# Feed-forward stage of an encoder layer: eight half-size block products replaced by seven (Winograd's form of Strassen), with PSUM banks read between products

## Chip, core and metric

One NeuronCore of one Trainium2 chip runs the whole layer as one program. The metric is the device time of one execution in microseconds (us). All data are float32. TensorE (PE in the profile) does the matrix products, VectorE (DVE) and ScalarE (ACT) the elementwise work, GpSimd (POOL) some of it, and SyncE (SP) issues most of the transfers.

## What is computed

The layer has four stages: input projection, two kinds of banded attention, output projection, and the feed-forward part. Only the last one is changed:

```
def conv_ffn(h, conv_state, w_gate_up, conv_w, conv_b, w_down):
    gate, up = jnp.split(jnp.einsum("bsd,df->bsf", h, w_gate_up), 2, axis=-1)
    ext = jnp.concatenate([conv_state.astype(gate.dtype), gate], axis=1)
    conv = conv_b
    for i in range(CONV_W):
        conv = conv + conv_w[i] * ext[:, i:i + t]
    y = jax.nn.silu(conv) * up
    return jnp.einsum("bsf,fd->bsd", y, w_down), ext[:, -(CONV_W - 1):]
```

There are 2112 tokens (2048 of a prompt and 64 of a sample), the model width is 1024, the feed-forward width 2816, and the convolution has three taps along the tokens. Its input is the normed residual stream, and its result is added to that stream.

## The kernel before

**Stages.** `project`, `attend`, `combine` and `ffn` run one after the other, with a barrier of all engines between them. Only `ffn` (line 1503 on) is touched, and the packing of `w_down` on the host (line 1879).

**Precision.** A float32 product is made from three faster ones. Each operand is split into a rounded part `hi` (ScalarE, a copy to the type fp32r) and a rest `lo` (VectorE or GpSimd, a subtraction). `dense` (line 74) then issues three matmuls for each 128x128 tile of the weights: hi·hi, hi·lo and lo·hi, all into the same PSUM bank. Every matmul is 128x128 weights by 128x352 tokens and brings its own weight load.

**Tiling.** The tokens are cut into 3 blocks of 704, and a block into two halves of 352 (`SUBS`). For a block, the 22 column tiles of the feed-forward width are taken in two parts of 11 (`PARTS`). A part first makes 11 pairs of gate and up tiles (`pair` on PE, with 8 tiles of depth each), and then 4 pairs of output tiles of the down projection with 11 tiles of depth, which are added into `acc` in SBUF. Each pair is four bank results: two weight tiles by two token halves, each as 24 or 33 matmuls. All loops but the ends are loops of the hardware (`Fori`).

**Who does what.** SP loads raw weights, one pair ahead (L1569). ScalarE splits off `w_hi` (L1673), copies the gate tile out of PSUM (L1690) and makes the SiLU (L1695). VectorE makes `w_lo` (L1731), the convolution (L1744, L1747, L1750), gate times up (L1780), the split of the product into `y_hi` and `y_lo` (L1783, L1785), and the additions into `acc` (L1793). The part of `h` for the next block is split during the current one, `h_hi` by ScalarE (L1682) and `h_lo` by GpSimd (L1604). GpSimd has nothing else to compute in this stage; its queue issues the loads of `h` and `acc` and the stores of the result. Each weight pair is split once per block and serves both token halves.

**Start and end.** The first `h` goes through `acc` (L1576), tile by tile. The three convolution taps and the bias come last in SP's queue (L1580), and only VectorE waits for them, after its first splits. At the end the output rows are stored one by one, then the two small convolution states (L1632, L1633).

Of the kernel before, what the change touches and what calls it, by code (L numbers as in the profile page):

```python
# [20 lines left out]
F32 = mybir.dt.float32  # L21
F32R = mybir.dt.float32r
# [4 lines left out]
P = 128  # L27
# [1472 lines left out]

def ffn(nc, h2T, x1T, w_gu, w_dn, conv, state, yT, gate_prompt, gate_sample):
# [4 lines left out]

    F_TILES = D_FF // P
    PARTS = 2  # L1510
    KF = F_TILES // PARTS
    DOWN = KD // 2
    PAIRS = KF + DOWN
    LAST = N_BLOCKS - 1
    CUT = SEQ - LAST * BLOCK
    H = 2
    with ExitStack() as ctx:
        m = Memory(nc, ctx, "ffn")
        h_raw = [m.sbuf(f"h_raw{i}", [P, BLOCK]) for i in range(2)]
        h_hi = m.sbuf("h_hi", [P, KD, BLOCK], F32R)  # L1520
        h_lo = m.sbuf("h_lo", [P, KD, BLOCK], F32R)
        y_hi = m.sbuf("y_hi", [P, KF, BLOCK], F32R)
        y_lo = m.sbuf("y_lo", [P, KF, BLOCK], F32R)
        acc = m.sbuf("acc", [P, KD, BLOCK])
        w_raw = [m.sbuf(f"w_raw{s}", [P, KF, P]) for s in range(2)]
        w_hi = [m.sbuf(f"w_hi{s}", [P, KF, P], F32R) for s in range(2)]
        w_lo = [m.sbuf(f"w_lo{s}", [P, KF, P], F32R) for s in range(2)]
        gate = m.sbuf("gate", [P, H + BLOCK])
        gate_s = m.sbuf("gate_s", [P, H + DEC])
        c1 = [m.sbuf(f"c1{j}", [P, SUB]) for j in range(SUBS)]  # L1530
        c2 = [m.sbuf(f"c2{j}", [P, SUB]) for j in range(SUBS)]
        silu = [m.sbuf(f"silu{j}", [P, SUB]) for j in range(SUBS)]
        y = [m.sbuf(f"y{j}", [P, SUB]) for j in range(SUBS)]
# [4 lines left out]
        z = [[m.psum(f"z{s}{i}", [P, 512]) for i in range(2)] for s in range(2)]  # L1538

        const_ld, acc_ld, y_st = m.sem("const_ld"), m.sem("acc_ld"), m.sem("y_st")  # L1540
        h_ld, w_ld = ([m.sem(f"{n}{i}") for i in range(2)] for n in ("h_ld", "w_ld"))
        w_hi_ok, w_lo_ok = ([m.sem(f"{n}{s}") for s in range(2)] for n in ("w_hi_ok", "w_lo_ok"))
        z_ok = [[m.sem(f"z_ok{s}{i}") for i in range(2)] for s in range(2)]
        z_free = [[m.sem(f"z_free{s}{i}") for i in range(2)] for s in range(2)]
        h0_ld = [m.sem(f"h0_ld{k}") for k in range(KD)]
        h_hi_ok, h_lo_ok, zero_ok = m.sem("h_hi_ok"), m.sem("h_lo_ok"), m.sem("zero_ok")
        p_lo_ok = m.sem("p_lo_ok")
# [6 lines left out]
        def loop(eng, n, count, body):  # L1554

            if n == 0:
                body(0)
            with eng.Fori(1 if n == 0 else 0, count) as i:
                body(i)
# [346 lines left out]
```

## Time and profile before

| what | value |
|---|---|
| time, median of 3 runs (lowest, highest) | 2816.32 us (2815.25, 2816.34) |
| profiled execution, first to last instruction | 2815.5 us |
| feed-forward stage, steady part of PE | 1295.9 to 2806.5 us |
| PE busy over the whole span | 94% |
| VectorE, ScalarE, GpSimd busy | 56%, 36%, 13% |
| share of the chain that ended last on the feed-forward matmuls | 53.7% |

The profile gives no time of its own for the profiled execution beside the span; the span lies 0.8 us under the median of the timed runs. Busy time counts an instruction from its start to its end, and an instruction that is held up inside the engine counts as busy. A matmul's recorded duration overlaps that of the next, so the rate of PE is read from the distance between starts.

### The profile page before, as it was taken

The numbers are of one execution on the slowest core, as the hardware profiler recorded it, in microseconds if no ns is written. First come the engines' busy times: TensorE is split into PE (matmuls) and PEld (weight loads), VectorE is DVE, ScalarE is ACT, GpSimd is POOL, SyncE is SP. The second block draws the span as 40 slices with busy tenths as digits, with TensorE's granted clock in tenths as the row PEclk, the third lists the DMA queues.
The fourth block names the chain that finished last, engine by engine and source line by source line (L and its number), as shares of the span: only waits on it lengthen the run. The fifth ranks groups of instructions, "written<-read, shape, count | busy, mean of one in ns | idle before, by whom it ended". The sixth has DMA issues, their size and how long they took to land.

```text
span 2815.5 us, 47774 instructions
## 1 busy us (share of the span) xinstructions
PE 2652.0 (94%) x17200; PEld 2610.1 (93%) x17200; DVE 1578.6 (56%) x2994; ACT 1017.1 (36%) x1882; POOL 370.2 (13%) x219
## 2 busy tenths in 40 slices
PE   6889899958999989986999999999999999999998
PEld 5889799948999988986999999999999999999998
DVE  5797886856767654545552553355245436534652
ACT  4635446447777753323221222122122212212220
POOL 3363620033222210000000001100000120000000
PEclk8989999979999998998999999999999999999999
DMA  4224233254434327545121222412111242221221
GB/s 171 80 83 148 73 111 101 88 120 106 104 75 103 78 75 254 181 173 202 67 81 54 70 72 94 164 67 79 63 67 67 97 157 67 73 69 61 68 85 68
DMA packets 166936, 282.80 MB, mean 100 GB/s; under 512 B 16940, under 2 KB 110220, under 8 KB 166732
## 3 DMA queue, kind: packets, MB, share of 16 engines
q1 hardware_dynamic: 159356, 257.44, 29.1%
q0 software_dynamic: 4848, 23.12, 2.3%
q10 hardware_dynamic: 2656, 1.26, 0.2%
q8 instruction: 44, 0.72, 0.1%
q14 instruction: 32, 0.26, 0.0%
HBM read 227.66 MB, written 55.69 MB: 101 GB/s over the span
## 4 chain that ended last, share of the span: by engine, by line
PE 54%; DMA 0%; SPq 0%; POOL 0%; DVE 0%; issue 0%; ACT 0%; POOLq 0%
PE ffn_z L81 54%; DMA ffn_acc<-h2T_scratch 0%; SPq L1576 0%; DVE ffn_h_lo L1736 0%; ACT ffn_h_hi L1682 0%; POOL yT L1627 0%; DVE ffn_acc L1793 0%; POOL gate_prompt L1633 0%; POOL gate_sample L1632 0%; SPq L1578 0%; POOLq L1631 0%; POOLq L1626 0%
## 5 line engine op out<-in xcount | busy, mean ns | idle before, releaser
L81 PE MATMUL ffn_z<-ffn_h_hi,ffn_w_hi 128*128 128x352 f32 x2112 | 680.5, 322 | 22.5 <-DVE ffn_w_lo L1731 22.0
L81 PE MATMUL ffn_z<-ffn_h_lo,ffn_w_hi 128*128 128x352 f32 x2112 | 679.8, 322 | 0.0
L81 PE MATMUL ffn_z<-ffn_h_hi,ffn_w_lo 128*128 128x352 f32 x2112 | 679.8, 322 | 0.0
L1673 ACT ACTIVATE ffn_w_hi<-ffn_w_raw 128x1024 fp32r<-128x1024 f32 (+1 forms) x180 | 205.5, 1142 | 717.4 <-PE ffn_z L81 715.9
L81 PEld LDWEIGHTS ffn_z<-ffn_h_hi,ffn_w_hi 128*128 128x128 f32 x2112 | 397.1, 188 | 24.8 <-DVE ffn_w_lo L1731 23.1
L81 PEld LDWEIGHTS ffn_z<-ffn_h_lo,ffn_w_hi 128*128 128x128 f32 x2112 | 397.2, 188 | 0.0
L81 PEld LDWEIGHTS ffn_z<-ffn_h_hi,ffn_w_lo 128*128 128x128 f32 x2112 | 397.2, 188 | 0.0
L81 PE MATMUL ffn_z<-ffn_y_lo,ffn_w_hi 128*128 128x352 f32 x1056 | 340.0, 322 | 0.0
L81 PE MATMUL ffn_z<-ffn_y_hi,ffn_w_hi 128*128 128x352 f32 x1056 | 339.7, 322 | 0.0
L81 PE MATMUL ffn_z<-ffn_y_hi,ffn_w_lo 128*128 128x352 f32 x1056 | 339.5, 321 | 0.0
L81 PE MATMUL project_z<-project_h_hi,project_w_hi 128*128 128x352 f32 x864 | 291.4, 337 | 39.2 <-DVE project_out L504 28.6
L81 PE MATMUL project_z<-project_h_lo,project_w_hi 128*128 128x352 f32 x864 | 287.2, 332 | 0.0
L81 PE MATMUL project_z<-project_h_hi,project_w_lo 128*128 128x352 f32 x864 | 286.2, 331 | 0.0
L1731 DVE TENSOR_TENSOR ffn_w_lo<-ffn_w_raw,ffn_w_hi 128x1024 fp32r<-128x1024 f32 (+1 forms) x180 | 238.9, 1327 | 37.7 <-ACT ffn_w_hi L1673 37.7
L1793 DVE TENSOR_TENSOR ffn_acc<-ffn_acc,ffn_z 128x352 f32 (+1 forms) x96 | 50.1, 522 | 341.8 <-PE ffn_z L81 341.8
L926 PE MATMUL attend_o<-attend_v,attend_prob_t 128*128 (+1 forms) x1680 | 223.3, 277 | 0.0
L81 PEld LDWEIGHTS project_z<-project_h_hi,project_w_hi 128*128 128x128 f32 x864 | 169.2, 196 | 45.8 <-DVE project_out L504 30.1
L926 PEld LDWEIGHTS attend_o<-attend_v,attend_prob_t 128*128 128x128 f32 x1680 | 209.9, 193 | 0.6
L1690 ACT ACTIVATE ffn_gate<-ffn_z 128x352 f32<-128x352 f32 x132 | 61.5, 466 | 396.8 <-PE ffn_z L81 396.8
L81 PEld LDWEIGHTS ffn_z<-ffn_y_hi,ffn_w_lo 128*128 128x128 f32 x1056 | 198.8, 188 | 0.0
L81 PEld LDWEIGHTS ffn_z<-ffn_y_lo,ffn_w_hi 128*128 128x128 f32 x1056 | 198.3, 188 | 0.0
L81 PEld LDWEIGHTS ffn_z<-ffn_y_hi,ffn_w_hi 128*128 128x128 f32 x1056 | 198.1, 188 | 0.0
(157 smaller groups left out, 4404.4 us busy)
## 6 DMA issues: line engine op xcount, KB each, us to landing
ffn_w_raw<-w_gu SPq DMA_DIRECT2D x132, 512.0 KB, 3.3
ffn_w_raw<-w_dn SPq DMA_DIRECT2D x48, 704.0 KB, 4.1
project_w_raw<-w_rv SPq DMA_DIRECT2D x30, 512.0 KB, 4.5
project_w_raw<-w_qk SPq DMA_DIRECT2D x24, 512.0 KB, 4.8
combine_w_raw<-w_o SPq DMA_DIRECT2D x24, 512.0 KB, 4.7
combine_o_raw<-oT_scratch SPq DMA_DIRECT2D x12, 704.0 KB, 5.9
combine_x<-xT SPq DMA_DIRECT2D x12, 704.0 KB, 7.7
x1T_scratch<-combine_x SPq DMA_DIRECT2D x12, 704.0 KB, 7.5
```

What stands on the lines that cost most here:

```text
L81: last = nc.tensor.matmul(out, w_parts[w](k), act_parts[a](k), start=(k == 0 and (w, a) == PASSES[0]), stop=(k == n_k - 1 and (w, a) == PA ...
L926: last = nc.tensor.matmul(o_ps[u % 2][:, head * P:(head + 1) * P], prob_t[u % 2][:, src:src + P], v[:, ds(tile + j, 1), pair * P:(pair + 1 ...
L1673: nc.scalar.activation(w_hi[s][:, 0:n_k, :], w_raw[s][:, 0:n_k, :], ACT.Copy).then_inc(w_hi_ok[s], 1)
L1690: nc.scalar.activation(gate[:, H + j * SUB:H + (j + 1) * SUB], z[0][j][:, 0:SUB], ACT.Copy)\
L1731: nc.vector.tensor_tensor(w_lo[s][:, 0:n_k, :], w_raw[s][:, 0:n_k, :], w_hi[s][:, 0:n_k, :].bitcast(F32), ALU.subtract).then_inc(w_lo_ok[s ...
L1793: nc.vector.tensor_tensor(part, part, z[s][j][:, 0:SUB], ALU.add).then_inc(z_free[s][j], 1)
```

## The change

The four blocks of a product C = A·B (token halves A1., A2. by depth halves; depth halves by the two weight tiles) were made from eight block products. Now they are made from seven. Let a group be one pair of weight column tiles: gate and up tile, or two output tiles. Its weights are four blocks b11, b12, b21, b22 (first or second half of the depth, first or second tile). There are 66 groups of gate/up (`gu`) with 4 tiles of half-depth `nk`, and 72 of the down projection (`dn`), with `nk` 2, or 1 in twelve of them. A product is `3 * nk` matmuls. The loop over 138 groups and 966 products is unrolled, in an order made by `ffn_schedule`, in which products 4 and 3 of a group come among the next group's first ones:

```
PART_SIZES = (2, 4, 4, 4, 4, 4)
WINO_SLOTS = 5
ACT_OF = {1: "A11", 2: "A12", 3: "S4", 4: "A22", 5: "S1", 6: "S2", 7: "S3"}
...
    for g, it in enumerate(groups):
        late = g and not groups[g - 1]["flush"]
        products.append((g, 1))
        if late:
            products.append((g - 1, 4))
        products.append((g, 6))
        if late:
            products.append((g - 1, 3))
        products += [(g, 7), (g, 2), (g, 5)]
        if it["flush"] or g == len(groups) - 1:
            products += [(g, 4), (g, 3)]
```

The down projection now takes the 22 tiles in six parts (2 tiles, then five times 4). Its four groups for a part come after the second gate/up group of the next part; the last part's come at the end of the block, after a `flush` group.

**PE.** Products 1, 6, 7 and 4 add up in one bank, which is read after 1, after 6, after 7 and after 4. Product 2 has a bank, 5 and 3 share one, and each of the three banks is doubled. PE waits at each product for its weights and for the reading it depends on:

```
-            def pair(g, hi, lo, n_k, ready=None):
...
+                elif q == 6:
+                    pe.wait_ge(x_gu_rd if it["kind"] == "gu" else x_dn_rd, it["n"] + 1)
+                elif q == 7:
+                    pe.wait_ge(sum2_ok, g + 1)
+                elif q == 4:
+                    pe.wait_ge(sum3_ok, g + 1)
...
+                elif q == 3:
+                    pe.wait_ge(c22_ok, g + 1)
...
+            for c, (g, q) in enumerate(products):
...
+                bank = {1: x_ps, 6: x_ps, 7: x_ps, 4: x_ps, 2: y_ps, 5: z_ps, 3: z_ps}[q][g % 2]
+                first, last = q in (1, 2, 5), q in (4, 2, 3)
...
+                pe.wait_ge(w_lo_ok, c + 1)
+                read_back(g, q)
+                for k in range(it["nk"]):
+                    if fresh:
+                        pe.wait_ge(op_lo_ok, unit_done(unit_at(g, k), name))
+                    for w, a in PASSES:
+                        mm = nc.tensor.matmul(
+                            bank[:, 0:SUB], (w_hi, w_lo)[w][c % R][:, k, :], (hi, lo)[a][name][:, k, :],
...
```

**Weights.** GpSimd makes four sums of the raw blocks for each group (`sums_early`, `sums_late`), and each of the seven weight operands is split by itself, up to four products ahead, in a ring of five slots:

```
+                nc.gpsimd.tensor_tensor(t1[g % 2][:, k, :], b12[g % 2][:, k, :], b11[:, k, :], ALU.subtract).then_inc(t1_ok, 1)
...
+                nc.gpsimd.tensor_tensor(t2[:, k, :], b22[g % 2][:, k, :], t1[g % 2][:, k, :], ALU.subtract).then_inc(t2_ok, 1)
...
+                nc.gpsimd.tensor_tensor(t3[:, k, :], b22[g % 2][:, k, :], b12[g % 2][:, k, :], ALU.subtract).then_inc(t3_ok, 1)
...
+                nc.gpsimd.tensor_tensor(t4[:, k, :], b21[:, k, :], t2[:, k, :], ALU.subtract).then_inc(t4_ok, 1)
...
+                nc.vector.tensor_tensor(w_lo[c % R][:, 0:nk, :], weight(g, q), w_hi[c % R][:, 0:nk, :].bitcast(F32),
+                                        ALU.subtract).then_inc(w_lo_ok, 1)
```

**Activations.** A unit is a pair of tiles, one of each half of the depth. GpSimd makes four sums S1 to S4 of it (128x352 each, `sums_of_unit`), and seven operands A11, A12, A22, S1 to S4 are split by ScalarE and VectorE (`split_unit`). There are 4 units of `h` and 11 of `y` in a block. The units of the next block's `h` are made in the last four `dn` groups of a block; the last unit of `y` is made after the `flush` group, before the `dn` groups that use it.

**Readings.** For gate/up, ScalarE copies the first bank after products 1, 6 and 7 and takes the second half's gate after 4 (with the first tap of the convolution, which moves from VectorE to ScalarE); VectorE adds the other banks to these copies. For the down projection VectorE adds banks into `acc` after 1, 4 and 2, ScalarE copies after 6 and 7, VectorE adds after 5 and 3, and GpSimd adds two sums into `acc`:

```
+                if q == 1 and not gu:
+                    dve.wait_ge(prod_ok, c + 1)
+                    add_x(g)
...
+                elif q == 5:
+                    dve.wait_ge(prod_ok, c + 1)
+                    dve.wait_ge(sum3_ok, g + 1)
+                    up = sum3[g % 2]
+                    nc.vector.tensor_tensor(up[:], up[:], z_ps[g % 2][:, 0:SUB], ALU.add).then_inc(c22_ok, 1)
...
+            def add12(g):
...
+                nc.gpsimd.tensor_tensor(part, part, sum2[g % 2][:], ALU.add).then_inc(add12_ok, 1)
```

**Queues.** SP issues four loads for a group, of 256 KB each for `gu` and 128 or 64 KB each for `dn`, the loads of `h` and `acc`, and the stores, two output rows at a time; GpSimd issues no transfers any more. ScalarE, too, now waits for the convolution taps before its first instruction.

## Rows read from the trace of the kernel before

**Rows 1.** Head of the page; the chain that ended last: start us, us, what.

```profile
span 2815.5 us, 47774 instructions
...
1295.94 1510.53 PE ffn_z L81 x9483
```

**Rows 2.** Stretches: us, PE, PEld, DVE, ACT, POOL busy (x), PEclk, DMA share, GB/s.

```profile
1400.00:1500.00 100.00, 100.00 (x629) 100.00 (x628) 45.71 (x78) 21.02 (x28) 0.00 (x0) 1.00 0.23 77
1700.00:1800.00 100.00, 100.00 (x629) 100.00 (x629) 30.76 (x42) 20.31 (x22) 24.25 (x22) 1.00 0.34 115
```

**Rows 3.** VectorE groups, feed-forward: out<-in xcount | busy us, mean ns | idle before <-releaser.

```profile
L1731 DVE TENSOR_TENSOR ffn_w_lo<-ffn_w_raw,ffn_w_hi 128x1024 fp32r<-128x1024 f32 x131 | 159.7, 1219 | 7.3 <-ACT ffn_w_hi L1673 7.3
L1747 DVE SCALAR_TENSOR_TENSOR ffn_c<-ffn_gate,ffn_conv,ffn_c 128x352 f32<-128x352 f32 x110 | 64.3, 585 | 10.5 <-DVE ffn_c L1744 3.7
L1785 DVE TENSOR_TENSOR ffn_y_lo<-ffn_y,ffn_y_hi 128x352 f32 x118 | 62.0, 526 | 14.5
L1793 DVE TENSOR_TENSOR ffn_acc<-ffn_acc,ffn_z 128x352 f32 x72 | 37.5, 522 | 252.8 <-PE ffn_z L81 252.8
L1747 DVE SCALAR_TENSOR_TENSOR ffn_c<-ffn_gate,ffn_conv,ffn_c 128x288 f32<-128x288 f32 x22 | 11.4, 518 | 0.8
L1747 DVE SCALAR_TENSOR_TENSOR ffn_c<-ffn_gate_s,ffn_conv,ffn_c 128x64 f32<-128x64 f32 x22 | 6.3, 285 | 0.8
L1736 DVE TENSOR_TENSOR ffn_h_lo<-ffn_acc,ffn_h_hi 128x704 fp32r<-128x704 f32 x7 | 6.2, 891 | 0.3
```

**Rows 4.** Groups of ScalarE instructions, the same stage and columns.

```profile
L1690 ACT ACTIVATE ffn_gate<-ffn_z 128x352 f32<-128x352 f32 x132 | 61.5, 466 | 396.8 <-PE ffn_z L81 396.8
L1682 ACT ACTIVATE ffn_h_hi<-ffn_h_raw 128x704 fp32r<-128x704 f32 x16 | 11.6, 775 | 0.0
```

**Rows 5.** Order of time (start us, us): VectorE, then GpSimd; last a GpSimd group.

```profile
2219.24 1.62 DVE L1731 TENSOR_TENSOR ffn_w_lo<-ffn_w_raw,ffn_w_hi 128x1408 fp32r<-128x1408 f32 x1
...
2219.97 2.46 POOL L1604 TENSOR_TENSOR ffn_h_lo<-ffn_h_raw,ffn_h_hi 128x704 fp32r<-128x704 f32 x1 [415.63 <-ACT ffn_h_hi L1682]
2223.30 1.71 POOL L1604 TENSOR_TENSOR ffn_h_lo<-ffn_h_raw,ffn_h_hi 128x704 fp32r<-128x704 f32 x1
...
L844 POOL TENSOR_TENSOR attend_q_lo<-attend_raw,attend_q_hi 128x1024 fp32r<-128x1024 f32 x16 | 37.9, 2366 | 54.3 <-ACT attend_q_hi L995 54.3
```

**Rows 6.** One VectorE subtraction in 76 to 119 us, then in 120 to 186 us.

```profile
L463 DVE TENSOR_TENSOR project_sq_lo<-project_sq,project_sq_hi 128x352 fp32r<-128x352 f32 x9 | 4.7, 523 | 2.0 <-ACT project_sq_hi L367 2.0
...
L463 DVE TENSOR_TENSOR project_sq_lo<-project_sq,project_sq_hi 128x352 fp32r<-128x352 f32 x6 | 5.7, 951 | 0.0
```

**Rows 7.** All engines in these stretches (columns as in Rows 2); a wait: us, times, longest.

```profile
76.00:119.00 43.00, 41.09 (x248) 39.57 (x249) 29.34 (x49) 30.32 (x57) 0.00 (x0) 1.00 0.28 93
120.00:186.00 66.00, 54.19 (x311) 52.48 (x309) 64.04 (x65) 25.25 (x48) 63.23 (x32) 0.90 0.22 72
...
PE project_z L81 <- DVE project_out L504: 10.6, 2, 5.4
```

**Rows 8.** Order of time, projection stage, GpSimd then VectorE.

```profile
126.66 1.70 POOL L631 TENSOR_TENSOR project_h_lo<-project_x_sq,project_h_hi 128x704 fp32r<-128x704 f32 x1
130.74 1.79 POOL L627 TENSOR_TENSOR project_x_sq<-project_x_sq,project_n_c 128x704 f32<-128x704 f32 x1
...
126.79 1.96 DVE L473 SCALAR_TENSOR_TENSOR project_corr<-project_tmp,project_r 128x352 f32<-128x352 f32 x1
130.89 2.02 DVE L488 TENSOR_TENSOR project_zc<-project_zg,project_cos 128x352 f32<-128x352 f32 x1
```

**Rows 9.** Start of the stage: the taps' load, its landing, and two matmuls.

```profile
1287.68 0.57 SPq L1580 DMA_DIRECT2D ffn_conv<-conv  x1
...
DMA to landing us min/median/max: 7.6/7.6/7.6
...
1290.51 0.49 PE L81 MATMUL ffn_z<-ffn_h_hi,ffn_w_hi 128*128 128x352 f32 x1
1290.80 0.49 PE L81 MATMUL ffn_z<-ffn_h_lo,ffn_w_hi 128*128 128x352 f32 x1
```

More of the change, by code:

```diff
@@ L1516, in ffn @@
     H = 2
+    R = WINO_SLOTS
+    LEAD = R - 1
+    HK = KD // 2
+    T1, T2 = slice(0, SUB), slice(SUB, BLOCK)
+    groups, products = ffn_schedule()
+    at = {gq: c for c, gq in enumerate(products)}
+    NG = len(groups)
+    gu_groups = [g for g in range(NG) if groups[g]["kind"] == "gu"]
+    dn_groups = [g for g in range(NG) if groups[g]["kind"] == "dn"]
+    H_UNITS = HK
+    Y_UNITS = sum(PART_SIZES) // 2
+    UNITS = H_UNITS + Y_UNITS
+    OP_AT = {name: j for j, name in enumerate(OPERANDS)}
@@ L1534, in ffn @@
+        sum2 = [m.sbuf(f"sum2{i}", [P, SUB]) for i in range(2)]
+        sum3 = [m.sbuf(f"sum3{i}", [P, SUB]) for i in range(2)]
+        y_raw = m.sbuf("y_raw", [P, 2, BLOCK])
+        s_raw = {n: m.sbuf(f"s_raw_{n}", [P, SUB]) for n in ("S1", "S2", "S3", "S4")}
         conv_sb = m.sbuf("conv", [P, F_TILES, 4])
@@ new lines, in store @@
+            def store(g):
+                it = groups[g]
+                sp.wait_ge(c11_ok, g + 1)
+                sp.wait_ge(c21_dn_ok, it["n"] + 1)
+                sp.wait_ge(add12_ok, it["n"] + 1)
+                sp.wait_ge(add22_ok, it["n"] + 1)
+                rows = slice(2 * it["i"], 2 * it["i"] + 2)
+                sp.dma_start(yT[rows, :, it["b"] * BLOCK:(it["b"] + 1) * BLOCK].rearrange("k p n -> p k n"), acc[:, rows, :])\
+                    .then_inc(y_st, 16)
+            for k in range(HK):
+                for half in range(2):
+                    sp.dma_start(acc[:, k + HK * half, :], h2T[k + HK * half, :, 0:BLOCK]).then_inc(h0_ld[k], 16)
@@ new lines, in _ @@
+            for g in range(1, NG):
+                load_weights(g)
+                it = groups[g]
+                if g == 2:
+                    load_acc(0)
+                final = it["kind"] == "dn" and it["p"] == len(PART_SIZES) - 1
+                if final and it["b"] < LAST:
+                    if it["i"]:
+                        load_h(it["b"] + 1, it["i"] - 1)
+                    if it["i"] == HK - 1:
+                        load_h(it["b"] + 1, it["i"])
+                if g - 2 in finals:
+                    store(g - 2)
+                    if groups[g - 2]["i"] == HK - 1 and groups[g - 2]["b"] < LAST:
+                        load_acc(groups[g - 2]["b"] + 1)
```

712 lines of the change are left out of this document (461 added, 251 removed).

## The prediction

> **What bounds the kernel now.** I read first the chain of work that ended last: from 1295.94 us on, one piece of 1510.53 us on PE alone, with 9483 matmuls [rows 1]. That is 159.3 ns from one matmul to the next. The stretches say the same: PE is busy in 100 of 100 us at full granted clock, VectorE in 31 to 46, ScalarE in 21 [rows 2]. So PE sets the time, and a matmul fewer is worth 0.159 us, as long as no other engine takes the place of PE. GpSimd is idle in most of the stage [rows 2], so its price has to be found where it works, and that view turned the forecast round.
>
> **What goes.** Before: 3 blocks x (22 x 96 + 8 x 132) = 9504 matmuls. After: 66 gate/up groups of 84, 60 down groups of 42 and 12 of 21, together 8316. 1188 x 0.1593 = 189.2 us less for PE. A gate/up group takes PE 13.38 us (15.29 before), a down group 6.69 or 3.35.
>
> **Prices of the elementwise work.** VectorE takes 526 ns for 352 elements, 891 for 704, 1219 for 1024 [rows 3]; by the line through the first two, 692 for 512, 426 for 256, 293 for 128. GpSimd takes 1.71 us for 704 when nothing holds it and 2.37 for 1024 [rows 5]; by that line 1.32 for 512, 0.99 for 352, 0.79 for 256, 0.53 for 128. ScalarE takes 466 ns for 352 and 775 for 704 [rows 4]: 0.61 for 512.
>
> ScalarE, gate/up group: seven weight splits 4.3, eight readings, taps and SiLUs at 0.47 are 3.7, half a unit 1.6: 9.6 of 13.38 us. It has room. VectorE alone: 7 x 0.692 for the splits, 4 x 0.585 for the convolution, 2 x 0.523 for gate times up, 3.5 x 0.526 for half a unit, 3 x 0.522 for readings and two short copies: 11.9 of 13.38. It would fit, too, if nobody disturbed it.
>
> **What VectorE and GpSimd do to each other.** In the projection stage the same subtraction of 352 elements takes 523 ns while GpSimd is idle and 951 ns while it works [rows 6]. The order of time shows how. GpSimd's subtraction runs from 126.66 to 128.36; VectorE's instruction with two SBUF inputs, started at 126.79, ends at 128.75. Again: GpSimd to 132.53, VectorE, started at 130.89, to 132.91 [rows 8]. Both times VectorE ends 0.38 to 0.39 us after GpSimd: it was held for all of GpSimd's instruction and did its own work then. The other way round, GpSimd's subtraction started at 2219.97 under a VectorE split that ends at 2220.86, and took 2.46 us instead of 1.71 [rows 5]. So a VectorE instruction that reads two operands from SBUF and a GpSimd one with two inputs do not run together; their times add. In that busy stretch both are "busy" in 64 and 63 of 66 us, PE has fallen to 54 and waits for VectorE [rows 7]. The Trainium skill states it as a rule (SBUF — State Buffer, "Who interferes with whom": two SBUF inputs on VectorE contend with a GpSimd instruction that reads SBUF, and the later one blocks fully). The trace agrees. VectorE instructions that read PSUM (the `add_x` kind) stay free.
>
> All of GpSimd's new work has two SBUF inputs, and on VectorE all but the readings and short copies. The shared time of a group:
> - Gate/up, blocks 0 and 1: VectorE 4.84 + 2.34 + 1.05 + 1.84 = 10.07, GpSimd 4 x 1.32 for the weight sums and 2 x 0.99 for half a unit = 7.24. Sum 17.3 us, against 13.38 for PE and 15.29 before. In block 2 the second half's two convolution steps become 2 x 0.518 + 2 x 0.285 [rows 3]: 17.75.
> - Down, depth 2: 7 x 0.426 + 4 x 0.79 + 2 x 0.99 = 8.12, against 6.69 and 7.65 before. Depth 1: 6.15, against 3.35.
> - A unit of `h`, in eight of the down groups: 7 x 0.526 + 4 x 0.99 = 7.6 more.
>
> Sum: 44 x 17.3 + 22 x 17.75 + 60 x 8.12 + 12 x 6.15 + 8 x 7.6 = 1773.5 us, where PE needs 1325. This is the new bound; VectorE's 1.9 us of readings and copies per gate/up group I cost at nothing, since they can run while GpSimd holds the port.
>
> **Start.** ScalarE now waits for the taps first. They are issued at 1287.68 and land 7.6 us later, at 1295.3 [rows 9]; the bytes in front are as many as before. GpSimd makes the first unit's sums and the first weight sums by then. After 1295.3: 28 operand splits 14.7, four weight splits 2.8, twelve GpSimd sums 11.9: 29.4 us of shared time, and PE, which needs the fourth unit's A11 for its first product, starts near 1320. Group 0's own 8.1 us stand in the big sum and are taken out: 1295.3 + 29.4 + 1765.4 = 3090.
>
> **After each `flush` group** PE waits for the reading of product 3, two multiplications and the last unit; the addition for the next product 1 is queued on VectorE behind all seven splits of that unit, and GpSimd finds nothing to do while the five products follow one another through readings. Below: 2 us in which the port stands idle; above: the whole of that run, 5 products of 1 us and three readings of 0.5 us with their splits, 8 us. I take 5, nearer to the middle since the splits go on beside it: 15 us for three.
>
> **Other edits.** SP issues four smaller loads per group with the same bytes in all; loads are issued about a group ahead, and all transfers together now move 77 to 115 GB/s [rows 2]. Nothing, if a group takes over 8 us. SP also waits for the `h` units before it loads the next block's first weights; the slow down groups (15.7 us) cover that. Unrolled code in place of loops: below nothing; above, whatever pause it brings on PE is covered by the 3.9 us per gate/up group that PE has to spare beside 17.3, and would show only if that cover goes. Nothing. The end: 9.0 us from the last matmul to the end of the span [rows 1] grow by one GpSimd addition and a store of twice the size: 11.
>
> Sum: 3090 + 15 + 11 = 3116 for the span; with the 0.8 us by which the median lies over it, **3117 us**, +300.
>
> **Ends of the sum.** A VectorE instruction that was held ended 0.38 us after GpSimd's [rows 8], against 0.52 for the whole of it [rows 6]: 0.14 us of each may not need the port. There are 16.5 such in a gate/up group and 7 in a down group, 0.14 x (16.5 x 66 + 7 x 72 + 7 x 8) = 231 less: lower end 2886. I keep the full durations, because the busy stretch of rows 7 left no pause that such an overlap would have made. If none of the readings hides, VectorE and GpSimd are in series: 1.9 x 66 + 2.6 x 72 = 312 more, 3429; half of it is my upper end, 3270, since GpSimd's two additions and four sums leave room for some.
>
> **Rivals.**
> - *PE stays the bound, faster.* The port: if GpSimd's work held VectorE for less than 3.3 us of a gate/up group instead of 7.2, the shared time would be under PE's 13.38. Then 2816 - 189, plus what is exposed: twelve depth-1 groups where VectorE needs 4.7 against 3.35 (16), eight groups with an `h` unit, 9.3 against 6.7 (21), three flushes at 9 (27), the start (17), fifteen units of `y` whose sums ScalarE awaits while PE's next reading is queued behind them, 1.2 each (18), the end (2): 2728 us. For it speaks that GpSimd could work in VectorE's pauses; against it, rows 5, 6 and 8. 0.12.
> - *The clock of PE.* At the start matmuls come 0.29 us apart, the lower level of 1.2 GHz, after a long idle stretch [rows 9]; with PE busy in 54 of 66 us the granted clock was 0.90 [rows 7]. At 0.29 a gate/up group takes PE 24.4 us; PE passes 17.3 as soon as more than 36% of the matmuls run so. At half of them: 1.6 x 66 + 1.3 x 72 = 199 more, 3316 us. The 0.90 speaks for a fifth of the time only. 0.08. The Trainium skill (TensorE: Matmul & The Clock Gate, "HAM oscillation — how this bites in real kernels") warns that gaps between bursts of matmuls bring the lower clock back; by it, a change that makes PE wait pays twice. Rows 7 show the mild form of that.
> - *The products overlap less than planned.* The bank is read between 1 and 6 and between 6 and 7; one product of the group before (1.9 or 0.96 us) covers a reading of 0.5 us and its waits. This adds only where the port is free; it is in the upper end.
>
> **Chances.** Port as the bound 0.80, PE as the bound 0.12, clock 0.08. The first's own range is 2886 to 3270. With the clock case it reaches to 3320; below I end at 2900, and leave out the fast case and the tails. A measurement of this kernel can tell about 0.2% from no change. Faster 0.13 (the PE case and a little of the first), within 0.2% 0.02, slower 0.85.
>
> **What would show it.** Right: in the feed-forward stage VectorE and GpSimd together busy for nearly all of each stretch, PE for some 75 of 100 us; VectorE subtractions of 512 elements at a mean well above 0.69 us; PE waiting for `w_lo` most; gate/up groups of 17 us. PE should start near 1320. Wrong: VectorE at its undisturbed durations beside GpSimd's, or PE at 159 ns spacing throughout and the stage ending before 2740; or a granted clock under 0.77 while VectorE has pauses.

## The result, and the profile after

The changed kernel takes 3202.74 us (median of four runs, 3193.88 to 3207.58), against 2815.78 for the kernel before on the same chip: a ratio of 1.138, 95% interval 1.136 to 1.140. The forecast was 3117 us in a range of 2900 to 3320. So sign and size hold, and the forecast is low by 86 us. Whether its reason holds is another question, and the larger part of what follows.

The head of the page after, with the engines' busy times (share of the span) and instructions:

```profile
span 3203.9 us, 50596 instructions
...
PE 2626.3 (82%) x16012; PEld 2545.7 (79%) x16012; DVE 2285.5 (71%) x4110; ACT 1562.0 (49%) x3367; POOL 1279.2 (40%) x1034
```

The stretches that answer to [rows 2], and one over the end of the first block:

```profile
1400.00:1500.00 100.00, 79.31 (x455) 76.94 (x453) 76.20 (x126) 48.32 (x107) 51.67 (x48) 0.93 0.20 61
1700.00:1800.00 100.00, 81.18 (x456) 79.62 (x455) 73.64 (x115) 45.58 (x98) 51.72 (x45) 0.88 0.19 59
...
1900.00:2000.00 100.00, 70.88 (x367) 69.14 (x366) 65.96 (x102) 41.04 (x91) 53.39 (x46) 0.80 0.38 130
```

TensorE had run 629 matmuls in each 100 us; now it runs 455. VectorE went from 31 to 46 of 100 us up to 75, and GpSimd from 0 and 24 to 52. No engine is full, and VectorE is idle in a quarter of the time. Counted over the instructions of the trace, VectorE or GpSimd or both are busy in 92, 89 and 82 us of these three stretches. That is close to the forecast's picture of two engines that hand one port to and fro without a pause, but not the whole of it, and what follows shows that this sign tells little.

VectorE's groups in the feed-forward stage (out<-in, form xcount | busy us, mean ns | idle time before them <-releaser), answering to [rows 3]:

```profile
L1923 DVE TENSOR_TENSOR ffn_w_lo<-ffn_t,ffn_w_hi 128x512 fp32r<-128x512 f32 x264 | 220.6, 836 | 120.9 <-ACT ffn_w_hi L1834 120.6
L1923 DVE TENSOR_TENSOR ffn_w_lo<-ffn_b,ffn_w_hi 128x512 fp32r<-128x512 f32 x198 | 156.4, 790 | 123.7 <-ACT ffn_w_hi L1834 123.6
L1929 DVE TENSOR_TENSOR ffn_y_lo_S<-ffn_s_raw_S,ffn_y_hi_S 128x352 fp32r<-128x352 f32 x132 | 153.9, 1197 | 24.0 <-ACT ffn_y_hi_S L1842 24.0
...
L1981 DVE TENSOR_TENSOR ffn_y_raw<-ffn_c,ffn_sum 128x352 f32<-128x352 f32 x132 | 95.7, 766 | 0.3
L1939 DVE SCALAR_TENSOR_TENSOR ffn_c<-ffn_gate,ffn_conv,ffn_c 128x352 f32<-128x352 f32 x110 | 73.1, 664 | 3.8 <-ACT ffn_gate L1879 2.2
L2018 DVE TENSOR_TENSOR ffn_sum<-ffn_sum,ffn_z 128x352 f32<-128x352 f32 x138 | 71.0, 515 | 11.0 <-PE ffn_z L1814 10.4
```

GpSimd's groups, its four weight sums of 512 columns, one addition into `acc` and one sum of a `y` unit:

```profile
L2087 POOL TENSOR_TENSOR ffn_t<-ffn_b,ffn_t 128x512 f32<-128x512 f32 x66 | 103.1, 1561 | 44.6 <-DVE ffn_w_lo L1923 44.6
L2082 POOL TENSOR_TENSOR ffn_t<-ffn_b 128x512 f32<-128x512 f32 x66 | 99.3, 1504 | 0.0
L2067 POOL TENSOR_TENSOR ffn_t<-ffn_b 128x512 f32<-128x512 f32 x66 | 96.5, 1462 | 38.9 <-DMA ffn_b<-w_gu 24.5 <-DVE ffn_w_lo L1923 9.7 <-issue 4.7
L2073 POOL TENSOR_TENSOR ffn_t<-ffn_b,ffn_t 128x512 f32<-128x512 f32 x66 | 90.0, 1364 | 114.5 <-DMA ffn_b<-w_gu 97.0 <-DVE ffn_w_lo L1923 12.3
L2115 POOL TENSOR_TENSOR ffn_acc<-ffn_acc,ffn_sum 128x352 f32<-128x352 f32 x72 | 80.6, 1120 | 227.1 <-DVE ffn_sum L2018 227.1
...
L2105 POOL TENSOR_TENSOR ffn_s_raw_S<-ffn_y_raw 128x352 f32<-128x352 f32 x41 | 49.9, 1218 | 0.0
```

Two things are to be read here. The mean of a VectorE instruction with two SBUF inputs tells how much it is held: 1197 ns for the 352-element split of a `y` unit, where [rows 3] have 526, because its neighbours in time are GpSimd's sums of the same unit; 836 and 790 for the weight splits. The addition that reads PSUM stays at 515, as forecast. The second thing is the last column. VectorE is idle in front of its weight splits, and the idle time ended with ScalarE's `w_hi`. The waits of the stage from 1320 us on, largest first (us in total, times, longest), show where this goes:

```profile
DVE ffn_w_lo L1923 <- ACT ffn_w_hi L1834: 402.7, 274, 5.6
PEld ffn_x L1814 <- DVE ffn_w_lo L1923: 367.5, 104, 8.1
PE ffn_x L1814 <- ACT ffn_sum L1851: 227.8, 47, 7.5
POOL ffn_acc L2115 <- DVE ffn_sum L2018: 227.1, 72, 7.8
ACT ffn_sum L1856 <- PE ffn_x L1814: 194.3, 125, 5.1
ACT ffn_c L1870 <- DVE ffn_gate L2004: 189.6, 66, 4.5
...
ACT ffn_w_hi L1834 <- POOL ffn_t L2073: 128.9, 56, 4.3
PE ffn_x L1814 <- DVE ffn_acc L1988: 106.5, 46, 7.8
```

TensorE waits for `w_lo`, as forecast. But VectorE is not late because it is busy: it waits 403 us for ScalarE, and ScalarE, busy in half of the stage, waits in part for GpSimd's sums (129 us in front of the weight split L1834 for one of the four sums, 117 in front of the splits of the `y` units' sums) and in part for TensorE and VectorE (L1856, L1870), which wait for it in turn. L1851 is ScalarE's reading of product 1 out of PSUM. TensorE waits 228 us for it, though the reading itself takes 0.45 us. Why it comes late stands in ScalarE's order of time after the second gate/up group of a pair (start us, us, what, idle before it):

```profile
1525.32 0.47 ACT L1861 ACTIVATE ffn_sum<-ffn_x 128x352 f32<-128x352 f32 x1 [1.21 <-PE ffn_x L1814]
1525.68 1.26 ACT L1842 ACTIVATE ffn_y_hi_A<-ffn_y_raw 128x352 fp32r<-128x352 f32 x3
1530.68 0.50 ACT L1842 ACTIVATE ffn_y_hi_S<-ffn_s_raw_S 128x352 fp32r<-128x352 f32 x1 [3.73 <-POOL ffn_s_raw_S L2098]
1531.70 0.50 ACT L1842 ACTIVATE ffn_y_hi_S<-ffn_s_raw_S 128x352 fp32r<-128x352 f32 x1 [0.52 <-POOL ffn_s_raw_S L2103]
1532.88 0.50 ACT L1842 ACTIVATE ffn_y_hi_S<-ffn_s_raw_S 128x352 fp32r<-128x352 f32 x1 [0.69 <-POOL ffn_s_raw_S L2105]
1534.05 0.50 ACT L1842 ACTIVATE ffn_y_hi_S<-ffn_s_raw_S 128x352 fp32r<-128x352 f32 x1 [0.67 <-POOL ffn_s_raw_S L2108]
1534.45 0.61 ACT L1834 ACTIVATE ffn_w_hi<-ffn_t 128x512 fp32r<-128x512 f32 x1
```

From 1525.68 to 1534.55 ScalarE's queue is taken by the seven splits of one `y` unit. It is working in 3.3 us of that and waiting for GpSimd in 5.6. GpSimd in turn had an addition (from 1525.07) and two weight sums in front of the unit's first sum, which starts at 1529.42. Every weight split, tap and reading that stands behind in ScalarE's queue waits too, and so does VectorE's queue, which waits for ScalarE. The same happens on a small scale wherever a split `w_hi` of a sum stands in front of a reading.

So two theories were to be told apart. **Theory P** (the forecast's): the port. GpSimd's reads hold VectorE, the shared time is the bound. **Theory Q** (theory L in the first expectations below): the queues. GpSimd's sums are late by their own length and order, and what waits for them stands in front of other work in ScalarE's and VectorE's queues.

### The profile page after: what moved, and what is told of

The parts are those of the page before. It is cut to its first block and busy times, and to the rows that moved or that the text cites. A ratio compares the mean times of both kernels' runs of the same rounds, so it can differ in the third digit from the quotient of the medians.

```text
span 3203.9 us, 50596 instructions
## 1 busy us (share of the span) xinstructions
PE 2626.3 (82%) x16012; PEld 2545.7 (79%) x16012; DVE 2285.5 (71%) x4110; ACT 1562.0 (49%) x3367; POOL 1279.2 (40%) x1034
## 5 line engine op out<-in xcount | busy, mean ns | idle before, releaser
L1923 DVE TENSOR_TENSOR ffn_w_lo<-ffn_t,ffn_w_hi 128x512 fp32r<-128x512 f32 (+2 forms) x552 | 343.8, 623 | 247.9 <-ACT ffn_w_hi L1834 247.2
L1814 PE MATMUL ffn_x<-ffn_h_hi_S,ffn_w_hi 128*128 128x352 f32 x528 | 203.4, 385 | 237.0 <-ACT ffn_sum L1851 227.8
L1923 DVE TENSOR_TENSOR ffn_w_lo<-ffn_b,ffn_w_hi 128x512 fp32r<-128x512 f32 (+2 forms) x414 | 274.6, 663 | 155.7 <-ACT ffn_w_hi L1834 155.6
L1834 ACT ACTIVATE ffn_w_hi<-ffn_t 128x512 fp32r<-128x512 f32 (+2 forms) x552 | 278.4, 505 | 180.6 <-POOL ffn_t L2073 128.9
L2073 POOL TENSOR_TENSOR ffn_t<-ffn_b,ffn_t 128x512 f32<-128x512 f32 (+2 forms) x138 | 143.3, 1039 | 288.5 <-DMA ffn_b<-w_dn 129.3
L2087 POOL TENSOR_TENSOR ffn_t<-ffn_b,ffn_t 128x512 f32<-128x512 f32 (+2 forms) x138 | 162.3, 1176 | 177.5 <-DVE ffn_w_lo L1923 163.3
L1834 ACT ACTIVATE ffn_w_hi<-ffn_b 128x512 fp32r<-128x512 f32 (+2 forms) x414 | 206.8, 499 | 35.3 <-PE ffn_x L1814 14.5
L1814 PE MATMUL ffn_x<-ffn_h_lo_S,ffn_w_hi 128*128 128x352 f32 x528 | 195.9, 371 | 0.0
L1814 PE MATMUL ffn_x<-ffn_h_hi_S,ffn_w_lo 128*128 128x352 f32 x528 | 195.9, 371 | 0.0
L1814 PE MATMUL ffn_z<-ffn_h_hi_S,ffn_w_hi 128*128 128x352 f32 x528 | 176.3, 334 | 0.0
L1814 PE MATMUL ffn_z<-ffn_h_lo_S,ffn_w_hi 128*128 128x352 f32 x528 | 174.3, 330 | 0.0
```

Source lines behind the costliest of these rows:

```text
L1814: mm = nc.tensor.matmul(bank[:, 0:SUB], (w_hi, w_lo)[w][c % R][:, k, :], (hi, lo)[a][name][:, k, :], start=first and k == 0 and (w, a) == ...
L1834: nc.scalar.activation(w_hi[c % R][:, 0:groups[g]["nk"], :], weight(g, q), ACT.Copy).then_inc(w_hi_ok, 1)
L1923: nc.vector.tensor_tensor(w_lo[c % R][:, 0:nk, :], weight(g, q), w_hi[c % R][:, 0:nk, :].bitcast(F32), ALU.subtract).then_inc(w_lo_ok, 1)
L2073: nc.gpsimd.tensor_tensor(t2[:, k, :], b22[g % 2][:, k, :], t1[g % 2][:, k, :], ALU.subtract).then_inc(t2_ok, 1)
L2087: nc.gpsimd.tensor_tensor(t4[:, k, :], b21[:, k, :], t2[:, k, :], ALU.subtract).then_inc(t4_ok, 1)
```

## Experiments

Ratios are against the kernel before on the same chip, with 95% intervals; "faster" and "slower" without a name are against the changed kernel's 3202.7 us.

**Same time, no reads.** Each of GpSimd's sums and additions becomes writes of a constant, which read nothing and take about as long:

```
+                for part in range(2):
+                    nc.gpsimd.memset(flat, 0.01).then_inc(pad_ok, 1)
+                    pads[0] += 1
+                    pool.wait_ge(pad_ok, pads[0])
+                nc.gpsimd.memset(flat[:, 0:size // 4], 0.01).then_inc(sem, 1)
...
-                nc.gpsimd.tensor_tensor(t2[:, k, :], b22[g % 2][:, k, :], t1[g % 2][:, k, :], ALU.subtract).then_inc(t2_ok, 1)
+                write_only(t2[:, k, :], t2_ok)
```

> All of GpSimd's sums of the feed-forward stage (four per weight group, four per unit, two additions into acc) are left out; in their place it writes constants, in as many steps as give about the same duration, with the same waits. It reads nothing from SBUF any more. Theory P (VectorE and GpSimd add on the shared port): VectorE's 512-element splits go back from 0.81 to 0.69 us and those of 352 from 1.20 to 0.53, and the time falls to 2730 to 2850 us. Theory L (GpSimd's work is late and PE waits for the chain of operands, whoever holds a port): the durations of GpSimd are as before, so the time stays at 3150 to 3220 us.

Measured: 3048.9 us, 1.083 (1.080 to 1.087): 154 us faster. VectorE and GpSimd in this kernel's feed-forward stage:

```profile
L1923 DVE TENSOR_TENSOR ffn_w_lo<-ffn_t,ffn_w_hi 128x512 fp32r<-128x512 f32 x264 | 182.1, 690 | 156.8 <-ACT ffn_w_hi L1834 155.5
...
L1929 DVE TENSOR_TENSOR ffn_y_lo_S<-ffn_s_raw_S,ffn_y_hi_S 128x352 fp32r<-128x352 f32 x132 | 69.3, 525 | 86.4 <-ACT ffn_y_hi_S L1842 86.4
```

```profile
L2064 POOL MEMSET ffn_t<- 128x512 f32 x528 | 278.5, 527 | 188.7 <-DMA ffn_b<-w_gu 125.3 <-DVE ffn_w_lo L1923 38.0 <-issue 5.9
...
L2067 POOL MEMSET ffn_t<- 128x128 f32 x264 | 54.0, 205 | 15.2
```

Neither expectation had this time: it lies between the two. VectorE is wholly free: 690 ns (the forecast's line had said 692) and 525 beside a GpSimd that is as long at work, 527 + 527 + 205 = 1259 ns a sum. VectorE's busy time falls by 317 us (2285.5 to 1968.7). Half of that, 154 us, is all that the time gets. As VectorE's instructions grow shorter its idle time grows, 120.6 to 155.5 us in front of the first group above: it was waiting for the same `w_hi` anyway. One caution: the length of a step is not exactly kept. From the start of its first write to the end of its third a step of 512 columns takes 1.37 us, where an unheld sum took 1.28 and the held ones 1.36 to 1.56 in the mean; over the stage that is 955 us in place of 985. So a few of the 154 us may be length and not port.

**Short, no reads.** The same with a single write for each (523 ns for 512 columns):

```
+            def write_only(dst, sem):
+                flat = dst if len(dst.shape) == 2 else dst.rearrange("p a n -> p (a n)")
+                nc.gpsimd.memset(flat, 0.01).then_inc(sem, 1)
```

> As the run before, but each of GpSimd's instructions writes its tile once: 0.53 us for 512 elements instead of some 1.4. Theory P: the port was all, so at most 40 us under the run with the same durations. Theory L: latency was all, so the time falls by 200 us or more against that run.

Measured: 2771.9 us, 0.985 (0.982 to 0.988). A further 277 us are gone although there was no port left to free, which is what theory Q (200 or more) had and theory P (at most 40) had not. TensorE is full again between the ends of blocks:

```profile
1400.00:1500.00 100.00, 99.57 (x621) 98.58 (x620) 74.21 (x155) 62.39 (x135) 20.87 (x53) 1.00 0.26 80
```

So of the 431 us between the changed kernel and one whose GpSimd is nearly free, 154 go with the reads (with the caution above) and 277 with the length of GpSimd's instructions. This is a split in one order of removal and not of two independent parts: a shorter instruction also holds the port for less time, and no run has short instructions that still read. Note that VectorE is as busy as in the changed kernel, 74 of 100 us, and now that is enough for 621 matmuls instead of 455. It also shows how little the idea can bring in this form: with GpSimd's work almost removed the seven products gain 42 us over the kernel before on the same chip (2813.8), not 189. What the ends of the blocks cost is still in it, and so is this order of the queues.

**One sum more.** The third weight sum is made twice:

```
+                nc.gpsimd.tensor_tensor(t3[:, k, :], b22[g % 2][:, k, :], b12[g % 2][:, k, :], ALU.subtract).then_inc(pad_ok, 1)
+                pool.wait_ge(pad_ok, g + 1)
```

> The third weight sum of each group is made twice, one after the other: 66 x 1.32 + 60 x 0.79 + 12 x 0.53 = 141 us more of GpSimd with two inputs from SBUF. Theory P: nearly all of it is added, 3310 to 3350 us. Rival (GpSimd is busy in only half of the stage and has pauses to put it in): 3200 to 3230 us.

Measured: 3257.1 us, 1.157 (1.154 to 1.161): 54 us slower, while GpSimd is busy 145.5 us longer (1279.2 to 1424.7). If shared time were the bound, all of it would have shown. Three eighths do, between the two expectations: there are pauses in which neither engine needs the port. Counted over the instructions of the changed kernel between 1320 and 3194 us, one of GpSimd's or one of VectorE's with two SBUF inputs is under way in 1512 of 1874 us, 81%.

**Four slots.** A weight is split three products ahead instead of four:

```
-WINO_SLOTS = 5
+WINO_SLOTS = 4
```

> Weights are split three products ahead instead of four. Theory P: the shared port sets the pace and a shorter lead costs little, under 40 us. Theory L: the waits of PE for w_lo are a lead that is too short for bursts of work, so one product less of it costs 100 us or more.

Measured: 3131.8 us, 1.113 (1.110 to 1.116): 71 us faster with less prefetch, which neither expectation had. It is what theory Q gives once the order of the queue is written out: `split_w(c + 4)` stands in front of the reading of product c. If the sum for it is not there yet, the reading waits too, and with it TensorE. Three ahead, the sum has one product more to be ready. TensorE's wait of 227.8 us for the reading L1851 is gone from the list, and its wait for the weights in the `x` bank, 26.3 us in the changed kernel from 1320 us on, takes over in part:

```profile
PEld ffn_x L1814 <- DVE ffn_w_lo L1923: 347.4, 134, 8.1
DVE ffn_w_lo L1923 <- ACT ffn_w_hi L1834: 312.2, 290, 2.8
PE ffn_x L1814 <- DVE ffn_w_lo L1923: 216.1, 64, 7.2
```

**Only the weight sums short; only the unit sums short.** As the second experiment, for `t1` to `t4` alone, and for S1 to S4 alone; one line of each:

```
-                nc.gpsimd.tensor_tensor(t1[g % 2][:, k, :], b12[g % 2][:, k, :], b11[:, k, :], ALU.subtract).then_inc(t1_ok, 1)
+                write_only(t1[g % 2][:, k, :], t1_ok)
```

```
-                nc.gpsimd.tensor_tensor(s_raw["S1"][:], a21, a22, ALU.add).then_inc(s1_ok, 1)
+                write_only(s_raw["S1"][:], s1_ok)
```

> GpSimd's four weight sums of each group are left out, one short write each in their place (0.53 us for 512 elements instead of 1.4, and no reading); its sums of the units and its additions stay. The weight sums are 5.3 of the 7.2 us of GpSimd's work in a gate/up group. If the waits come from GpSimd's total work: 430 x 0.7 = 300 us less, 2880 to 2930 us. If they come from the unit that is split in one burst, with ScalarE held until the sums S1 to S4 are there: only the port's part, 80 to 120 us less, 3080 to 3120 us.

> The reverse: the sums S1 to S4 of the units and the additions into acc... only S1 to S4 are left out, short writes in their place; weight sums and additions stay. Unit sums are 45 units x 3.95 = 178 us of GpSimd. From the total work: 80 us less, 3110 to 3140 us. From the burst (each unit holds ScalarE for the sums, then the next readings come late): 150 to 250 us less, 2950 to 3050 us.

Measured: 2975.1 us, 1.057 (1.053 to 1.061), 228 faster; and 3102.5 us, 1.102 (1.096 to 1.109), 101 faster. Both lie outside all of their expected ranges. The first is between the two. The second is 8 us below the range of GpSimd's total work and over 50 us above that of the burst, so the unit sums weigh little more than their share of the work. Both count. Together 329 of the 431; the last 102 belong to the additions into `acc` and to what the parts hide of one another, which no run separates.

**Spread units.** This one computes everything. The seven splits of a unit no longer stand in one piece in the queues of ScalarE and VectorE; one goes behind each weight split (two for `h` units), and GpSimd makes S3 and S4 after the late weight sums:

```
-                    split_unit(unit_of(g - 1))
+                    pending.extend((unit_of(g - 1), name) for name in OPERANDS)
...
                 split_w(c + LEAD)
+                split_some()
```

> Same arithmetic. The seven splits of a unit are no longer made in one burst on ScalarE and VectorE but one with each product (two for the next block's h), and S3 and S4 are summed after the late weight sums. Theory B (ScalarE, held by the burst, copies the first bank too late, and PE waits): the waits of PE for that copy, 228 us, go for the most part, 3000 to 3100 us. Theory P (the shared port is full): the same work in another order, 3170 to 3210 us.

Measured: 3150.4 us, 1.119 (1.112 to 1.126): 53 us faster with the same instructions in another order. The time lies between the two expectations, nearer to theory P's, but the wait that theory B named has gone for the most part, from 227.8 us to 90.3 (L1864 is the same reading here); other waits of TensorE grew instead:

```profile
PE ffn_x L1814 <- ACT ffn_sum L1864: 90.3, 47, 4.3
```

**Spread units and four slots.**

```
-WINO_SLOTS = 5
+WINO_SLOTS = 4
```

> The run before with four weight slots instead of five. If the four slots gained 71 us by freeing ScalarE and VectorE from waits for operands that are not ready, the gain adds to the spreading: 2930 to 3050 us. If both removed the same wait: within 30 us of the spread kernel with five slots.

Measured: 3073.0 us, 1.092 (1.088 to 1.096): 130 us faster, about the sum of the two (53 + 71 = 124). So the gains add, as the first expectation had it, though its range (2930 to 3050) was too low.

**Five slots, three ahead.** Four slots change two things, the order and the memory. Here five slots stay and only the order is that of four:

```
-    LEAD = R - 1
+    LEAD = R - 2
```

> All of the reference is computed. Spread units and five slots, but a weight is split three products ahead instead of four: the order of every engine's instructions is then that of the kernel with spread units and four slots (3073 us), and only the slot of a weight comes free one product earlier. Theory Q (what the fourth product ahead costs is that a split which waits for GpSimd's sum stands in the queue in front of a reading of PSUM): as those 3073 us, 3060 to 3080. Rival M (four slots were faster for a reason of the memory or the slots' own, such as where the tiles lie): it stays at the 3150 us of five slots. If it is faster than both, below 3055, a late slot had cost time too.

Measured: 3072.0 us, 1.091 (1.089 to 1.093), against 3073.0 with four slots and 3150.4 four ahead. The order of the queue is the whole effect; in this order the fifth slot is worth nothing. This is theory Q by itself: no instruction more or less, no byte more or less, 78 us. TensorE's wait for the reading is nearly nothing now, 7.9 us where it was 90.3 and 227.8, and the stretch of 1400 to 1500 us has 496 matmuls in place of 455:

```profile
PE ffn_x L1814 <- ACT ffn_sum L1864: 7.9, 16, 1.0
1400.00:1500.00 100.00, 85.13 (x496) 81.55 (x495) 79.93 (x131) 47.94 (x110) 55.32 (x50) 0.97 0.21 64
```

That leaves 300 us to the 2772 of the short writes. GpSimd's instructions and VectorE's with two SBUF inputs are now under way in 86% of the time (81% in the changed kernel). The port may be worth more here than the 154 us that it was worth behind the worse order; this kernel without the reads was not tried.

**Operands kept in DRAM.** The weights are the same in all three blocks. Block 0 stores each finished operand (high and low part) and blocks 1 and 2 fetch it into the ring, so that GpSimd makes no weight sums there and nobody splits weights. First with four slots, then five:

```
+                if is_made(c):
+                    sp.wait_ge(w_lo_ok, at[(g, q)] + 1)
+                    sp.dma_start(cache(c, nk), both(c, nk)).then_inc(kept[c % R], 16)
+                else:
+                    slot_free(sp, c)
...
+                    sp.dma_start(both(c, nk), cache(c, nk)).then_inc(fetched[c % R], 16)
```

> All of the reference is computed. Spread units and four slots as in the run before it; besides, block 0 stores each finished weight operand (high and low part of every product, 512 KB for 512 columns) to DRAM, and blocks 1 and 2 fetch these straight into the ring: there GpSimd makes no weight sums, and ScalarE and VectorE split no weights. Theory Q (the excess is what GpSimd's sums do, by the port and by the queues that wait for them): block 0 stays near the 585 us of a block with four slots and spread units, blocks 1 and 2 fall to the 485 us or less that a block took with short writes in place of all sums, so about 2850 us, 2800 to 2900; GpSimd's busy time falls by about 450 us, VectorE's by about 400. Rival D (transfers take over): a block of fetched operands is 115 MB, 240 GB/s at 485 us, where the busiest slice of the page of before shows 254 GB/s; if 200 GB/s is what holds, blocks 1 and 2 take 575 us each and the time is about 3030 us, with TensorE waiting for the fetches. Rival P (the port alone): blocks 1 and 2 gain only the stretching, 50 us each, about 2970 us.

> All of the reference is computed. As the run with the stored operands, but with five slots: tells whether depth helps once blocks 1 and 2 fetch their operands. Theory Q: in block 0 the order of the splits costs a third of the 71 us that four slots had gained (24 us slower there), while in blocks 1 and 2 there is no split to stand in the way, and a fifth slot gives each fetch 1.9 us more: 24 us slower than the four slots if fetches are hidden. Rival D: fetches are late, and the fifth slot gains 20 to 60 us over four.

Measured: 2994.4 us, 1.063 (1.061 to 1.065), and 2944.1 us, 1.045 (1.042 to 1.048), the fastest kernel of this study that computes everything, and still slower than before. The five-slot kernel in block 0 and in block 1:

```profile
1400.00:1500.00 100.00, 82.80 (x482) 79.41 (x481) 74.98 (x126) 48.79 (x110) 52.28 (x47) 0.97 0.77 269
2000.00:2100.00 100.00, 95.01 (x566) 90.57 (x565) 44.37 (x92) 27.73 (x60) 21.08 (x22) 0.99 0.80 256
2200.00:2300.00 100.00, 98.73 (x616) 97.56 (x615) 46.13 (x97) 30.85 (x67) 16.45 (x18) 1.00 0.83 270
```

Counted by thirds of the matmuls of the stage, its blocks take 631, 510 and 498 us, and those of the kernel before 508, 505 and 504. So with weight sums and weight splits gone the seven products draw level in block 1 and gain 6 us in the last block, and block 0, which pays for all three, loses 123. In the middle of block 1 TensorE is nearly full (616 matmuls in 100 us, against 629 before); what keeps the block at 510 us is mainly its end.

Theory Q's number was missed: 2850 us for the four-slot kernel, 144 too low. Rival P's 2970 is the nearest, and by its number alone: blocks 1 and 2 gained some 50 us each over the spread kernel with four slots, but the fifth slot then gained another 61 in the two together, which no saving at the port explains. With five slots it is rival D that came out (20 to 60 us over four slots; 50 measured), while theory Q had a loss of 24. From 1400 to 2900 us transfers run at 225 to 278 GB/s, and in the four-slot kernel TensorE waits 88 us for fetches in blocks 1 and 2, in the five-slot one 58. The same wait shows on PEld (80 us in the five-slot kernel), and the two must not be added. In the five-slot kernel 25 of TensorE's 58 us lie in three waits near the ends of blocks 0 and 1, of 9.3, 6.1 and 9.9 us. The last is at 2469 us, and SP's issues show where it comes from (start us, us, what):

```profile
2449.57 0.32 SPq L1772 DMA_DIRECT2D ffn_w_both<-w_cache_scratch  x1
2450.04 0.39 SPq L1794 DMA_DIRECT2D yT<-ffn_acc  x1
2457.91 0.37 SPq L1785 DMA_DIRECT2D ffn_acc<-x1T_scratch  x1
2458.33 2.72 SPq L1772 DMA_DIRECT2D ffn_w_both<-w_cache_scratch  x5
```

The load of the next block's `acc` (L1785) waits for the stores of the old one. Five fetches stand behind it in SP's queue and are issued in a row as soon as it has gone, behind a load of 2.8 MB, and those whose landing the trace shows landed after 12 to 14 us. It is theory Q's fault once more, now in the queue of the transfers.

What might still pass the kernel before is a first block that does not pay: eight products there while the operands are made on the side, or the sums made in the attention stage. Neither was tried, nor was a block 0 that splits three products ahead with all operands kept. The 2772 us of the short writes say that not much more than 42 us can be hoped for, unless the ends of the blocks shrink too.

**Half of the operands kept.** Only the four operands made of sums are stored and fetched, the other three are loaded and split in each block, three products ahead:

```
         def is_made(c):
-            return groups[products[c][0]]["b"] == 0
+            return groups[products[c][0]]["b"] == 0 or products[c][1] in (1, 2, 3)
...
+                if q == (1 if g + 1 < per_block else 6):
+                    load_b1(g + 1)
```

> All of the reference is computed. Block 0 stores only the operands made of sums (four of seven) and blocks 1 and 2 fetch those; the three quarters of the weights that are used as they are get loaded and split in every block. Five slots, splits three products ahead. The transfers fall from 275 to 206 GB/s at TensorE's pace of 13.4 us a group. Theory D (the fetches' 115 us of waits in blocks 1 and 2 are a matter of the rate): they fall below 40 us, block 0 takes 590 us (613 with everything stored and four ahead), blocks 1 and 2 480 and 460 us: about 2860 us, 2840 to 2890. Rival S: the waits were of the latency and of full slots, not of the rate, and the splits that come back (three in seven, with VectorE's 0.7 us each) take what is left: blocks 1 and 2 stay at 508 and 484 us or more, 2920 us or above.

Measured: 3207.2 us, 1.141 (1.138 to 1.144): 263 us slower than with all of them kept, far outside both expectations, so as a whole it decides nothing about rate or latency. Block 0 took 587 us (590 expected), from its first addition at L2105 to that of block 1. The 115 us of waits from which the expectation started were PE's and PEld's added, so the same waits counted twice. The fault is the edit's, and of the kind that this study is about. SP's issues in block 1 (start us, us, what):

```profile
2133.74 0.38 SPq L1758 DMA_DIRECT2D ffn_b<-w_gu  x1
2137.14 5.46 SPq L1777 DMA_DIRECT2D ffn_w_both<-w_cache_scratch  x2
2143.32 0.33 SPq L1738 DMA_DIRECT2D ffn_b<-w_gu  x1
```

and what ScalarE's weight splits waited for:

```profile
ACT ffn_w_both L1900 <- DMA ffn_b<-w_dn: 243.6, 46, 7.4
...
ACT ffn_w_both L1900 <- DMA ffn_b<-w_gu: 180.4, 41, 6.9
```

The load of a raw quarter (L1738) stands in SP's queue behind fetches (L1777) that wait for a slot, which comes free only as TensorE advances. In blocks 1 and 2 SP waits 770 us for TensorE in front of the fetches, and 24 us for the load L1738's own condition. ScalarE waits 424 us for the raw loads, mostly for that order; the load L1750 also waits 136 us for VectorE by its own condition. Loads on a queue of their own were not tried, so the cause is read from the trace and not shown by a run.

## Why the forecast came out, and where it did not

- **PE 189 us less work, and no longer the bound.** Right. 79.3 us of work in 100, where "some 75" was forecast.
- **The prices of single instructions.** Right. 690 ns for VectorE's 512 columns undisturbed (692 forecast), and the start: the fourth unit's A11 is used at 1316.49 us, forecast near 1320. GpSimd's were a little too high: where VectorE did nothing beside it, it took 1.28 us for 512 columns (1.32), 0.93 for 352 (0.99), 0.74 for 256 (0.79) and 0.46 for 128 (0.53).
- **A held instruction costs GpSimd's whole duration.** Right for a pair that meets (1197 ns against 526), and the first experiment shows that the reads are what does it. Over the stage, though, VectorE's instructions with two SBUF inputs and GpSimd's were under way together for 597 us and were lengthened by 460 (317 on VectorE, 143 on GpSimd, against the durations where nothing held them): most of the overlap is holding, not all of it. The forecast went wrong from here on: "their times add" is true of two instructions, and the sum made it true of all of them.
- **"This is the new bound."** This is the step that failed, though the forecast time came near. The shared time of 1773.5 us was taken as a path that nothing interrupts. One of the port's users is under way in 1512 of 1874 us, and in the remaining 362 neither is. The sign that was named for it, VectorE and GpSimd together busy for nearly all of each stretch, can't decide: they are in 92, 89 and 82 us of the three stretches above, and in 87, 88 and 84 of the run without reads, where the port holds nobody. The forecast gave the port 3117 - 2728 = 389 us, the distance to the rival in which PE stays the bound; freed of it the kernel gains 154. (The 2772 us with short writes come within 44 of that rival's 2728.) One sum more costs 54 us of 145. What was missing is the waiting in the queues, where ScalarE and VectorE stand before a sum that is not ready, with readings of PSUM behind them. 131 us of it are shown to be order alone: 3202.7 to 3072.0, with the same instructions. The 277 us between the two kinds of short writes are the length of the sums in these queues, burst and lead included; how much of that would be left in the better order no run separates. In the forecast it stood only in a rival's list, as 18 us for fifteen `y` units.
- **Why the number was near all the same.** By luck: two errors have opposite signs. From 1320 us to the end of the stage the forecast's sum had 1765 us in which the port is held; one of its users is under way in 1512. Of the 253 too much, some 45 are GpSimd's prices, and the rest is overlap that held nobody and records of one engine that overlap each other a little. The pauses that it did not have are 362. The difference, 109, less the 15 given for the flushes, is near the 86 by which the forecast was low.
- **The groups one by one.** A gate/up group takes 17.0 us in the steady part of block 0 (20.6, 11.8, 22.8 and 12.75 us for the four groups of a part, read from one addition at L2018 to the next), forecast 17.3. The mean is right and the pattern is not the forecast's: the two long groups are those in which a unit is split in one piece. A down group of depth 2 takes 9.3 (8.12), one of depth 1 8.1 (6.15), and one with an `h` unit 18.4 (15.7): over 51, 12 and 6 groups that is 59 + 24 + 16 = 99 us more. A `flush` group and the down group after it take 35.0 us in the mean, with an `h` unit in two of the three (35.6 with the 5 us), 2 us less in all, and the other gate/up groups give 12 back: 85 of the 86.
- **The readings and copies of VectorE cost nothing.** Their busy time did not show, but their place in the queue did. The split four products ahead was costed at nothing, and one product less was worth 71 us in the changed kernel and 78 with the units spread.
- **The clock.** The granted clock was 0.904 over the span, 0.80 to 0.93 in the stretches above; as [rows 7] had it, and not the half-time at the lower level of that rival. In 1400 to 1500 us a matmul takes 79.31 / 455 = 174 ns busy, against 159 before. It follows the pauses: with short writes the granted clock is 1.00 in that stretch. What it adds by itself was not tried.

## What to carry to other kernels

Before a chain over four engines is costed by the busy time of its fullest engine or port, write out each in-order queue around one wait: what stands behind the instruction that waits, and who waits for that. Prefetching further ahead is not free on a queue that also carries the release of the bottleneck; here one product less of lead was worth 78 us, and the spreading of a burst 53 us, both without one instruction changed. And an algorithm that trades matmuls for sums has to be priced at the sums' latency through the slowest engine: seven products for eight saved 189 us of TensorE, and with all of GpSimd's sums nearly free 42 us of them arrived.

## What the runs showed of the hardware

- GpSimd's writes without reads do not touch VectorE at all: 690 and 525 ns beside memsets that keep GpSimd busy for 828 us of the stage, where the sums had for 967. With two-input sums in their place it was 836 and 1197 ns. The Trainium skill has the rule for the reads (SBUF — State Buffer, "Who interferes with whom"), and these runs agree with it.
- A write of 128x512 takes GpSimd 527 ns, of 128x128 205 ns; a sum of two 128x512 inputs took 1.28 us where the trace shows it unheld (start 1514.62 us in the kernel after), 1.36 to 1.56 in the mean of each of the four weight sums.
- A stream of 225 to 278 GB/s through one queue, up to 512 KB a piece, kept the DMA engines busy in 0.68 to 0.83 of the time (stretches of 100 us, 1400 to 2900, kernel with the stored operands and five slots). A fetch of 512 KB landed after 4.5 us in the median, where the kernel before's loads of that size in this stage took 3.3. The rate alone need not be why: its loads of 512 KB in the projection stage took 4.5 and 4.8 us.
